# Two loops per expert over blocks of 32 tokens, and a fourth weight buffer for the gates of odd experts

## The edit

Every expert now runs two loops over its blocks, with a count read from a table: the first does gate, up, both folds and the gather of the next block, and stores each block's hidden rows; the second does down and combination. The branch with extra code, its buffers and its semaphores are gone. A fourth 32 KB slot, `gate_b`, lies where the mixer's activations were; even experts take their gate from the ring, odd ones from `gate_b`. The gate of expert 1 is loaded when the last normed activations are written (`hg_ready`), without waiting for the routing. SyncE's order for expert e is then up(e), down(e), gate(e+1): up waits for all up passes of the expert before, down for all its down passes, and the gate follows the down without a wait of its own. The last down matrix comes in four pieces, each with a semaphore. The small buffers of the expert stage move; the loads of the router's weights move behind the reload of x, the scaling of these weights moves by one step, and the load of the final gain moves from the end of the mixer to the arrival of the last down piece.

```diff
@@ buffers @@
-        wr = cq[...][:, 0:KC * 36].rearrange("p (c e) -> p c e", c=KC)
+        wr = krt[:, 0:KC * 36].rearrange("p (c e) -> p c e", c=KC)
...
+        gate_b = nc.alloc_sbuf_tensor_at("gate_b", [P, 2 * SLOT], F32, offset=mix_at)
+        gain_last = ring[:, 0, 0:D]
...
@@ SyncE @@
-            with sp.Fori(1, NE) as e:
-                used = sp.value_load(tables[0:1, 3, bass.ds(e, 1)], min_val=1, max_val=65)
-                for m in range(3):
-                    sp.wait_ge(weights_used, e * 3 + (m + 1 - 3))
-                    sp.wait_ge(extra_used[m], used)
-                    w = a[("w_gate", "w_up", "w_down")[m]][0, bass.ds(e, 1)].rearrange("a b c -> (a b) c")
-                    sp.dma_start(ring[:, 2 * m:2 * m + 2, :].rearrange("p s n -> p (s n)"), rows_of(m, w)).then_inc(slot_full[2 * m], 16)
+            sp.wait_ge(hg_ready, 12)
+            sp.dma_start(gate_b[:, :], rows_of(0, a["w_gate"][0, 1])).then_inc(gate_b_full, 16)
+            sp.wait_ge(routed, 2)
...
+            def up_down_next(e, dst, signal):
+                before = sp.value_load(tables[0:1, 0, bass.ds(e, 1)], min_val=1, max_val=NE + 20)
+                sp.wait_ge(up_done, before)
+                sp.dma_start(ring[:, 2:4, :].rearrange("p s n -> p (s n)"), expert_rows("w_up", 1, e)).then_inc(slot_full[2], 16)
+                sp.wait_ge(down_done, before)
+                sp.dma_start(ring[:, 4:6, :].rearrange("p s n -> p (s n)"), expert_rows("w_down", 2, e)).then_inc(slot_full[4], 16)
+                sp.dma_start(dst, expert_rows("w_gate", 0, e + 1)).then_inc(signal, 16)
...
+            with sp.Fori(1, NE - 2, 2) as e:
+                up_down_next(e, gate_a, slot_full[0])
+                up_down_next(e + 1, gate_b[:, :], gate_b_full)
...
+            sp.wait_ge(down_done, before)
+            for c in range(4):
+                sp.dma_start(ring[:, 4 + c // 2, D * (c % 2):D * (c % 2 + 1)],
+                             rows_of(2, a["w_down"][0, NE - 1])[:, D * c:D * (c + 1)]).then_inc(down_last[c - 1] if c else slot_full[4], 16)
@@ GpSimd @@
-            pool.wait_ge(hg_ready, 12)
-            pool.dma_start(gain, a["norm_final"]...).then_inc(s_gfin, 16)
+            pool.wait_ge(down_last[2], 17)
+            pool.dma_start(gain_last, a["norm_final"]...).then_inc(s_gfin, 16)
@@ TensorE @@
-            def expert(e, at, first):
...
+            def expert(e, odd):
+                first = pe.value_load(tables[0:1, 0, bass.ds(e, 1)], min_val=0, max_val=NE + 20)
+                count = pe.value_load(tables[0:1, 1, bass.ds(e, 1)], min_val=1, max_val=MAXB)
+                with pe.Fori(0, count) as k:
+                    it = first + k
+                    pe.wait_ge(xg_ready, it + 1)
+                    pe.wait_ge(comb_added, first * 12 + 6)
+                    gate_full(e, odd)
+                    gate_or_up(xg, 0, odd, 2).then_inc(gate_done, 1)
+                    matrix_full(1, e)
+                    gate_or_up(xg, 1, odd, 4).then_inc(up_done, 1)
+                    pe.wait_ge(h_copied, it * 2 + 1)
+                    pe.wait_ge(hT_ready, it + 1)
+                    pe.wait_ge(comb_added, first * 12 + 8)
+                    fold(0).then_inc(folded, 1)
+                    pe.wait_ge(pick_ready, it + 2)
+                    gather(pickr, 0, gathered)
+                    pe.wait_ge(h_copied, it * 2 + 2)
+                    pe.wait_ge(silu_ready, it + 1)
+                    fold(1).then_inc(folded, 1)
+                    pe.wait_ge(g_copied, it + 2)
+                    pe.wait_ge(comb_added, first * 12 + 12)
+                    gathered_T(gsb, 1, transposed)
+                tail = pe.value_load(tables[0:1, 2, bass.ds(e, 1)], min_val=0, max_val=16)
+                after = first + count
+                with pe.Fori(0, count) as k:
+                    it = first + k
+                    pe.wait_ge(hT_ready, after + 1)
+                    pe.wait_ge(comb_added, it * 12 + 12)
+                    pe.wait_ge(gates_ready, it + 1)
+                    gates_T(gpick, gt_full)
+                    pe.wait_ge(h_picked, it + 1)
+                    down(hT, e, tail + 1).then_inc(down_done, 1)
+                    pe.wait_ge(xg_ready, after + 1)
+                    pe.wait_ge(gt_copied, it + 1)
+                    pe.wait_ge(y_copied, it + 1)
+                    combine(gT, yb, comb_full, comb_added, it * 12 + 12)
...
+            with pe.Fori(0, NE - 1, 2) as e:
+                expert(e, False)
+                expert(e + 1, True)
```

More of the change, by code:

```diff
@@ L256, in trunk_layer_kernel @@
         gate = work[:, w0 + 252:w0 + 258].rearrange("p (i k) -> p i k", i=3)
-        dest, rank, high, place, placex = (
-            work[:, w0 + 258 + 6 * k:w0 + 264 + 6 * k].rearrange("p (i k) -> p i k", i=3) for k in range(5))
+        rank, place, shift = (work[:, w0 + 258 + 6 * k:w0 + 264 + 6 * k].rearrange("p (i k) -> p i k", i=3) for k in range(3))
         w0 += 288
@@ L270, in trunk_layer_kernel @@
         assert w0 <= 2560, w0
[L272 to L287, removed]
+        gate_b = nc.alloc_sbuf_tensor_at("gate_b", [P, 2 * SLOT], F32, offset=mix_at)
+        b_end = 2 * SLOT - KC * T - LC * KEYS
+        gain_last = ring[:, 0, 0:D]
+        xg = cq[:, :, :].rearrange("p c t -> p (c t)")[:, b_end:b_end + 512].rearrange("p (c j s) -> p c j s", c=4, j=4)
+        gsb = work[:, 0:512]
+        hsb = [b[:, :].rearrange("p (c q) -> p c q", c=4) for b in (work[:, 512:1024], const[:, C_COS:C_COS + 512])]
+        yb = krt[:, 0:512]
+        gT = const[:, C_ROT:C_ROT + T]
+        sil = work[:, w0:w0 + 128].rearrange("p (c s) -> p c s", c=4)
+        assert w0 + 128 <= 2560 and b_end + 512 <= LC * T
+        eq, eqg = (work[:, 2560 + 192 * k:2752 + 192 * k].rearrange("p (i k s) -> p i k s", i=3, k=2) for k in range(2))
+        pick, pickr = (work[:, 2944 + 96 * k:3040 + 96 * k].rearrange("p (i s) -> p i s", i=3) for k in range(2))
+        gpick = work[:, 3136:3520].rearrange("p (i s) -> p i s", i=3)
+        placeg = work[:, 3520:3526].rearrange("p (i k) -> p i k", i=3)
+        hTs = work[:, 3536:3536 + MAXB * 4 * B].rearrange("p (b q) -> p b q", b=MAXB)
+        hT = work[:, 4816:4816 + 4 * B]
         m_hi_ready, m_lo_ready = sem("m_hi_ready"), sem("m_lo_ready")
@@ L423, in late_loads @@
             sp.wait_ge(psum_full, full(f"K{H - 1}_1"))
+            sp.dma_start(gain, a["norm_ffn"].to_broadcast([P, D])).then_inc(s_gffn, 16)
+            sp.wait_ge(psum_full, full(f"PV{H - 1}"))
+            sp.wait_ge(s_stage, 64)
+            sp.wait_ge(ssq_full, 4)
+            for i, (t0, tn) in enumerate(TILES):
+                sp.dma_start(xtile[0:tn, i, :], x_src[i]).then_inc(s_xagain, 16)
             sp.dma_start(wr[:, :, 0:G], a["w_router_group"][0].rearrange("(c p) e -> p c e", p=P)).then_inc(s_router, 16)
@@ L429, in late_loads @@
                          a["b_router_expert"].rearrange("a g e -> a (g e)").to_broadcast([P, NE])).then_inc(s_router, 16)
[L430 to L436, removed]
         used_by = {n: last for n, _, last in w1}
@@ new lines, in _ @@
+            gate_a = ring[:, 0:2, :].rearrange("p s n -> p (s n)")
+            with sp.Fori(1, NE - 2, 2) as e:
+                up_down_next(e, gate_a, slot_full[0])
+                up_down_next(e + 1, gate_b[:, :], gate_b_full)
+            before = sp.value_load(tables[0:1, 0, NE - 1:NE], min_val=1, max_val=NE + 20)
+            sp.wait_ge(up_done, before)
+            sp.dma_start(ring[:, 2:4, :].rearrange("p s n -> p (s n)"), rows_of(1, a["w_up"][0, NE - 1])).then_inc(slot_full[2], 16)
+            sp.wait_ge(down_done, before)
@@ L542, in _ @@
             running_sum(acc_att, H, lambda h: pool.wait_ge(drained["act"], drain_count[f"PV{h}"]), heads_summed)
-            pool.wait_ge(hg_ready, 12)
-            pool.dma_start(gain, a["norm_final"].rearrange("(a d) -> a d", a=1).to_broadcast([P, D])).then_inc(s_gfin, 16)
+            pool.wait_ge(down_last[2], 17)
+            pool.dma_start(gain_last, a["norm_final"].rearrange("(a d) -> a d", a=1).to_broadcast([P, D])).then_inc(s_gfin, 16)
         @block.tensor
@@ L807, in _ @@
                 if n == 0:
[L808 removed]
                     pe.wait_ge(rooted, 2)
                 else:
+                    if n == 1:
+                        pe.wait_ge(wr_scaled, 1)
                     router(n - 1)
@@ L853, in gates_T, with gate_full @@
                 last.then_inc(signal, 1)
+            def gate_full(e, odd):
+                if odd:
+                    pe.wait_ge(gate_b_full, e * 8 + 8)
+                else:
+                    pe.wait_ge(slot_full[0], e * 8 + expert_count(0))
+                    pe.wait_ge(slot_full[1], expert_count(1))
             def matrix_full(m, e):
@@ L857, in matrix_full, with gate_or_up @@
                 pe.wait_ge(slot_full[2 * m + 1], expert_count(2 * m + 1))
-            def gate_or_up(x, m, bank):
-                w = ring[:, 2 * m:2 * m + 2, :].rearrange("p s (c n) -> p (s c) n", c=8)
```

(146 more changed lines are left out.)

120 lines of the change are left out of this document (11 added, 109 removed).

## What the kernel has to compute

```python
def hier_moe(x2, w_rg, b_rg, w_re, b_re, w_gate, w_up, w_down):
    ...
    top_p, top_i = lax.top_k(e_prob, TOP_K)            # 2 experts of the token's group
    gate = g_p * top_p / jnp.sum(top_p, axis=-1, keepdims=True)
    ...
    def expert_block(args):                            # for the tokens of expert e
        rt, rg, e = args
        xb = x_pad[rt]
        hb = jax.nn.silu(xb @ w_gate[e]) * (xb @ w_up[e])
        return (hb @ w_down[e]) * rg[:, None]
    ...
    return jax.ops.segment_sum(out, row_tok, num_segments=T + 1)[:T]
```

## Baseline

| what | before |
|---|---|
| time, median of 3 | 1521.75 us (1521.0 to 1523.71) |
| the profiled execution | 1520.95 us, span 1518.7 us |
| busy: TensorE, VectorE, ScalarE, GpSimd | 1343.1, 596.3, 347.2, 32.0 us |
| granted clock of TensorE, mean | 0.925 |
| moved by DMA | 473.91 MB, 312 GB/s over the span |
| chain that ended last | PE 52%, DMA 41%, DVE 3% |

### Its profile

How to read it: one execution, slowest core, us unless ns; L and a number is a source line. 1 busy time by engine, 2 the same in 40 slices (tenths; PEclk the granted TensorE clock), 3 DMA queues, 4 the chain that set the end, 5 groups by cost and what they waited for, 6 DMA issues and landing times.

```text
span 1518.7 us, 22119 instructions
## 1 busy us (share of the span) xinstructions
PE 1343.1 (88%) x8510; PEld 714.1 (47%) x8511; DVE 596.3 (39%) x1183; ACT 347.2 (23%) x591; POOL 32.0 (2%) x41
## 2 busy tenths in 40 slices
PE   5999999999999999788888888888889988887885
PEld 4989999566666663232222322322323322223221
DVE  6335444044574443242243234224324422332344
ACT  5332322123453322111111111111211111111113
POOL 1000000000000000000000000000000000000000
PEclk9999999999999989999898888988989989889887
DMA  9454451023353368999999999999989999999994
GB/s 323 132 166 137 161 167 60 10 70 111 92 180 112 132 284 358 411 434 433 430 430 435 432 430 432 434 431 430 433 362 397 432 434 431 432 432 433 431 432 180
DMA packets 69607, 473.91 MB, mean 312 GB/s; under 512 B 9516, under 2 KB 46512, under 8 KB 55680
## 3 DMA queue, kind: packets, MB, share of 16 engines
q1 hardware_dynamic: 68640, 470.85, 76.0%
q0 software_dynamic: 832, 2.48, 0.5%
q10 hardware_dynamic: 96, 0.02, 0.0%
HBM read 469.97 MB, written 3.38 MB: 312 GB/s over the span
## 4 chain that ended last, share of the span: by engine, by line
PE 52%; DMA 41%; DVE 3%; issue 2%; ACT 1%; SPq 0%; DVEq 0%; ACTq 0%
DMA ring<-in_w_down 41%; PE ps L879 11%; PE ps L579 5%; PE ps L580 5%; PE ps L581 5%; PE ps L864 3%; PE ps L640 2%; PE ps L667 2%; PE ps L730 2%; PE ps L731 2%; PE ps L732 2%; PE ps L743 2%; PE ps L841 2%; PE ps L661 1%; PE ps L870 1%
## 5 line engine op out<-in xcount | busy, mean ns | idle before, releaser
L1561 DVE TENSOR_TENSOR hreg<-ps,hreg 128x512 f32<-128x512 f32 (+1 forms) x396 | 239.6, 679 | 290.2 <-PE ps L890 290.2
L864 PE MATMUL ps<-ring,mix 128*32 128x512 f32 x2112 | 281.6, 681 | 30.4 <-DMA ring<-in_w_up 17.9
L879 PE MATMUL ps<-ring,mix 128*32 128x512 f32 x1056 | 166.2, 787 | 60.6 <-DMA ring<-in_w_down 53.1
L890 PE MATMUL ps<-mix 32*128 32x512 f32 (+1 forms) x792 | 156.3, 612 | 26.4 <-ACT mix L1234 25.6
L1191 ACT COPY mix<-ps 128x512 f32<-128x512 f32 x66 | 70.5, 1069 | 448.3 <-PE ps L864 448.3
L864 PEld LDWEIGHTS ps<-ring,mix 128*32 128x32 f32 x2112 | 74.6, 122 | 207.8 <-issue 177.8
L579 PE MATMUL ps<-xT_hi,w_hi 128*128 128x320 f32 (+1 forms) x528 | 165.5, 313 | 4.9 <-DVE w_lo L1299 2.9
L580 PE MATMUL ps<-xT_lo,w_hi 128*128 128x320 f32 (+1 forms) x528 | 164.5, 312 | 0.0
L581 PE MATMUL ps<-xT_hi,w_lo 128*128 128x320 f32 (+1 forms) x528 | 164.4, 311 | 0.0
L1299 DVE TENSOR_TENSOR w_lo<-ring,w_hi 128x1024 fp32r<-128x1024 f32 (+1 forms) x66 | 76.7, 1205 | 105.9 <-ACT w_hi L1006 105.9
L879 PEld LDWEIGHTS ps<-ring,mix 128*32 128x32 f32 x1056 | 40.0, 138 | 160.7 <-issue 103.9
(11 more groups left out here) (259 smaller groups left out, 1187.5 us busy)
## 6 DMA issues: line engine op xcount, KB each, us to landing
ring<-in_w_gate SPq DMA_DIRECT2D x31, 4096.0 KB, 22.1
ring<-in_w_up SPq DMA_DIRECT2D x31, 4096.0 KB, 23.7
ring<-in_w_down SPq DMA_DIRECT2D x31, 4096.0 KB, 23.7
ring<-in_w_in SPq DMA_DIRECT2D x32, 1024.0 KB, 8.2
ring<-in_w_o SPq DMA_DIRECT2D x16, 1024.0 KB, 6.8
hreg<-in_x_prompt SPq DMA_DIRECT2D x4, 1024.0 KB, 6.2
ring<-in_w_up SPq DMA_DIRECT2D x2, 2048.0 KB, 11.6
ring<-in_w_gate SPq DMA_DIRECT2D x2, 2048.0 KB, 8.2
```

Source lines behind the costliest of these rows:

```text
L864: last = pe.matmul(ps[r:r + B, bank, :], x[:, k % 4, k // 4, :], w[:, k, :], start=k < 4, stop=k >= KC - 4)
L879: last = pe.matmul(ps[B * j:B * (j + 1), 4, :], h[:, c, :], w[:, c, 512 * j:512 * j + 512], start=c == 0, stop=c == 3)
L890: pe.matmul(ps[0:tn, COMB_BANKS[u % 8], :], gates[r, t0:t0 + tn], rows[r, :], start=True, stop=True).then_inc(full_sem, 1)
L1561: dve.tensor_tensor(h, ps[0:tn, COMB_BANKS[u % 8], :], h, ALU.add).then_inc(signal, 1)
```

## Expected

Transfers were taken to bound the kernel from first to last expert, so only start, two-block expert and tail could change: minus 3.5, plus 3, minus 4 us, sum minus 4.5 us, 1517.3 us, range 1510 to 1525 us.

## Timing with the edit

New time over old: 1.0021, so close to no change.

The change made the kernel slightly slower: 1526.81 us against 1523.45 us (medians of 12 runs each, the kernel before timed again beside it), ratio 1.0021 with a 95% interval of 1.0012 to 1.0031. The forecast was 1517.3 us, 1510 to 1525 us. The runs of the kernel after lie between 1520.7 and 1529.5 us, those of before between 1520.4 and 1523.9 us. The profiled execution took 1525.53 us, span 1523.7 us.

A forecast was written before the change was run, and what follows sets the result against it.

The forecast's parts named there:

- the start: First experts' loads: the early gate of expert 1 fills the hole, transfers pause twice more, down issued earlier; minus 3.5 us.
- the expert with two blocks: Both gate/up rounds, then both downs: transfers idle 11 to 12 us, against dips costing 9.4 us now; plus 3 us.
- the end: Last down pass, in four pieces: only the last quarter, 1.35 us, follows the load, instead of 5.38 us; minus 4 us.
- What bounds the kernel: First to last expert: transfers bound, near 432 GB/s, about 9.7 us a matrix; no gain for the 30 experts of one block.
- The final gain's load: At the tail: unhindered, it should land before the additions end; in the slower case it stalls the end by 2 us.
- The strongest way to slower: Branches and table reads: start gains nothing, two-block dip grows 7 us, gain's load stalls 2 us; 1527 us; slower 0.21.
- The gate's place behind the down: Two-block expert: the fourth slot can't help, as its gate is issued behind the next down; part of the plus 3 us.

## Looking back

### Why the prediction was wrong

The forecast was 4.5 us faster, from three terms: the start minus 3.5 us, the expert with two blocks plus 3 us, the end minus 4 us. The kernel became 3.2 us slower (ratio 1.0021). In the profiled pair the terms measured minus 7.2, plus 7.1 and plus 3.2 us, so all three were off, and the end by most. The main cause is the expert with two blocks: with its second block left out the change is 0.28% (4.3 us) faster than the kernel before without it, and with it 0.21% slower, so that one expert costs 7 to 7.5 us more than before and turns a gain into a loss.

- **What bounds the kernel** was right. Except around the start, the expert with two blocks and the end, weights arrive at about 430 GB/s in both kernels, and with the second block left out both take 349.8 us from the landing of the up matrix of expert 19, the one with two blocks, to that of expert 31.

- **The start** had the right sign and was too small. The forecast counted the earlier issue of the second expert's down load, 3.5 us, and took it that transfers would pause twice. Counted from the issue of the first up load, that down was issued 4.1 us earlier, but the traces show a lead of 6 to 7 us at expert 19. In the profiled pair 5.0 us of it stand when that down lands: the gate is there before, and the down was issued (590.80 us) while the up was still arriving (594.3 us), so there was no second pause. The other 2.2 us come after it, where loads now land 9.7 us apart and at first stood up to 10.7 us apart before. The issue alone is not what counts: when the first load into the fourth slot was made to wait for the first gate pass, the down was issued 3.2 us earlier than before and still landed 1.5 us later. That kernel took 1530.94 us, 0.41% more than the kernel after, and its lead was gone: 614.4 us to the landing of expert 19's up, against 608.0 us with the early gate and 615.2 us before the change.

- **The expert with two blocks** is the term of the sum that was mis-sized: plus 3 us forecast, plus 7.1 us measured in the traces (15.3 us after, 8.2 us before, each against a run without the second block). The picture was right: both rounds of gate and up, then both downs, then the next down's load, with a gate behind it that can't help. The sizes failed one by one. The next down left 42.2 us after the up's landing, not 40 us; 1.1 us of this is the second down pass, which ran at a low clock (4.72 us instead of 3.64 us). It landed 12.2 us after its issue, where loads in a full queue land 9.7 us apart, so starting from an idle queue cost 2.5 us and not the 1 us or so allowed for. And the loss before was 8.2 us, not the 9.4 us read from the GB/s line. On that start from idle the Trainium skill, in DMA: Bandwidth & Descriptors, the part on the anatomy of one DMA, gives a fixed cost of about 2.0 us per transfer beside the time of its bytes, for transfers that GpSimd issues; the loads here are issued by SyncE, and their 2.5 us lie near it.

- **What made it dear** is a wait that the forecast priced (12.8 us for a down with its additions) but did not set against the kernel before, where the second down started amid the additions of the first, 9.1 us behind its start. After the change the transpose of the second block's gates waits for all 12 additions, and the second down starts 13.9 us behind the first. With that wait alone cut to 7 additions, the kernel took 1521.01 us, ratio 0.9996 against before: 3.8 us came back, about half of the 7 us and enough to undo the loss. Its profiled execution shows the second down 11.0 us behind the first, 2.9 us less, but not the gain in landings (366.1 us from expert 19's up to expert 31's, against 365.1 us), since two passes there ran at a low clock (5.80 and 6.22 us). What is left of the 7.1 us after these 2.9 us and the 1.1 us of clock, about 3 us, is an estimate for the two rounds of gate and up ahead of the first down; no run isolated them.

- **The end** is the step that failed outright: minus 4 us forecast, plus 3.2 us measured in the profiled pair and about nothing on average. The forecast took it that the last down still waits for its load. In the new order TensorE does the last up's pass, two folds, the gather of a next block and the transposes behind the up's landing; before, the gather was done ahead of it. The down started 13.4 us after that landing in the profiled execution, 3.5 us after its last piece had landed, so the four pieces had nothing to hide. Of the 13.4 us the clock made 2.7: the last up's pass took 6.36 us, not 3.64 us. With that pass at 3.64 us (in the run with ScalarE's table loaded once) it was 10.3 us, still 0.4 us behind the last piece. From the last up's landing to the end, five kernels with the new end took 35.1 to 39.4 us, 37.0 us on average; two with the old one took 36.2 and 37.4 us. With the gather moved ahead of the up pass and ScalarE's table loaded once it took 33.8 us, 1.3 us less than with the table alone, and the kernel 1522.12 us, ratio 1.0004. The final gain's load, which the forecast feared a little, held nothing: issued at 1494.56 us, it landed 5.0 us later, and its first use was at 1511.84 us.

- **The strongest way to slower** named 1527 us, which is near the 1526.81 us measured, through branches and table reads that delay the first down and the expert with two blocks, a start that gains nothing and the gain's load. Its 7 us more for the expert with two blocks is the size measured, but TensorE's longest idle stretch there, 3.79 us, ended with VectorE's additions; the start did gain, and the gain's load held nothing. That its total came out so near was luck. The most visible change on the page, ScalarE's 92 us more of busy time, is 66 table loads of 1.28 us, and without them the kernel took 1525.15 us, ratio 1.0031: no gain. The Trainium skill, in ScalarE activation tables: per-element evaluation and per-set limits, the part on table sets in the compiler and the runtime, says that the back end places the loads per block of code; the trace agrees, with two loads in every pass of the new inner loop and one in the whole expert stage before.

- **The gate's place behind the down,** which the forecast gave as the reason that the fourth slot can't help, was no fault that this swap alone could mend. With the gate ahead of the down the kernel took 1536.10 us, ratio 1.0096, 11 us more than the kernel after: the down then lands a matrix later, TensorE is late for the next up, and the two-block expert and the end both cost more.

### What to carry to other kernels

When transfers bound a kernel, look for the few places where TensorE sets the end: the first unit, a unit with double work, the last one. Price each by the whole list of passes from the landing of its last input to the release of the next buffer, in the new order and in the old one alike; a split of the last load pays only where the engine is waiting for that load. A new loop order that put unneeded work of the next unit behind the last input, and a wait for all additions where one for some was enough, cost nothing in the steady stream here, and up to their length in those places.

### What the runs showed of the hardware that was not expected

The granted clock of TensorE set the price of the two places that were on the chain. The same up pass at the end took 6.36 us in the kernel after, after 3.33 us of idle TensorE, and 3.64 us in the run with ScalarE's table loaded once, after 0.62 us of idle and a gate pass that had itself taken 6.55 us. The length of the idle stretch alone does not set the time: in the run with the early gate held back the same pass took 5.09 us after 4.99 us of idle. The windows view shows the clock (the column before the last two), first for the kernel after around that pass, then for the other run:

```profile
1484.00:1491.00 7.00, 6.61 (x35) 1.68 (x35) 0.00 (x0) 0.18 (x1) 0.00 (x0) 0.58 1.02 424
```
```profile
1486.00:1490.00 4.00, 3.86 (x35) 1.23 (x35) 0.00 (x0) 0.80 (x2) 0.00 (x0) 1.00 1.01 420
```

0.58 is near the lower of the two levels (1.2 GHz), 1.00 the full 2.4 GHz. While transfers were the limit such a pass at half speed cost nothing: with the second block left out, the stretch from expert 19's up to expert 31's took 349.8 us at a granted clock of 0.88 before the change and 0.93 after it. At the second down of the two-block expert (4.72 or 6.22 us instead of 3.64 us) and at the last up it lay on the chain. The 12 runs of the kernel after spread over 8.8 us, those of the kernel before beside them over 3.5 us, but the kernel before spread over 5.1 to 7.0 us beside the experiments; that the clock makes the scatter was not tested.
